# The order of three ScalarE and VectorE steps against DMA-fed weight casts, in a hybrid SSD and attention block

## What was changed

Three orders change; no instruction is added or taken away. (1) The Silu of the third tile (tile 2, `SUM_DT`) moves on ScalarE from the middle of step 3 to step 2, behind the copy of q and ahead of the cast of one more weight piece. (2) In each feed-forward block ScalarE's Silu comes ahead of the last of the block's casts (`late_hi`), not behind it. (3) VectorE's product likewise comes ahead of the last low half (`late_lo`). In the last block, which has two pieces, the high and low half of block 3's result now follow the first piece and not the second.

```diff
@@ ScalarE, q_moves
                     sc.copy(halves(q_tok[:]), ps[:, 6:8, :]).then_inc(S("q_in"), 1)
+                    tile_silu(SUM_DT)
                     hi(PIECE["q", KT - 1] + LEAD)
@@ ScalarE, the loop over tiles
-                tile_silu(i - 1)
+                if i != SUM_DT + 1:
+                    tile_silu(i - 1)
                 fill(MID[i])
@@ ScalarE, feed-forward
-                for m in range(pieces):
+                for m in range(pieces - 1):
                     late_hi(LPIECE["ffn", n, m] + LEAD2)
-                    if m == 1 and n >= 2:
+                    if m == min(1, pieces - 2) and n >= 2:
                         f_high(n - 2)
...
                 sc.activation(g_act[n % 2][:, 0:w], ps[:, 2 + 2 * (n % 2), 0:w], ACT.Silu, scale=stat[:, 11:12]
                               ).then_inc(S("g_done"), 1)
+                late_hi(LPIECE["ffn", n, pieces - 1] + LEAD2)
@@ VectorE, feed-forward
-                for m in range(pieces):
+                for m in range(pieces - 1):
                     late_lo(LPIECE["ffn", n, m] + LEAD2)
-                    if m == 1 and n >= 2:
+                    if m == min(1, pieces - 2) and n >= 2:
                         f_low(n - 2)
...
                 ve.scalar_tensor_tensor(f_tok[n % 2][:, 0:w], ps[:, 3 + 2 * (n % 2), 0:w], stat[:, 11:12], g_act[n % 2][:, 0:w],
                                         ALU.mult, ALU.mult).then_inc(S("f_done"), 1)
+                late_lo(LPIECE["ffn", n, pieces - 1] + LEAD2)
```

## What the kernel has to compute

```python
h = rmsnorm(x, pre_mix_norm)
z, xBC, dtf_raw, dtb_raw, q, k, v, gate_a, gate_b = split(h @ w_in)
xs, Bm, Cm = split(silu(depthwise_conv(xBC, conv_w, conv_b)))   # five taps
dt_f, dt_b = softplus(dtf_raw + dt_bias_f), softplus(dtb_raw + dt_bias_b)
y = bidirectional_ssd(xs, dt_f, dt_b, A_f, A_b, Bm, Cm) + D_skip * xs
y_ssd = rmsnorm(y * silu(z), ssd_norm) @ w_ssd_proj
y_attn = windowed_gqa(q, k, v, attn_sink) @ w_attn_proj
mix = (sigmoid(gate_a) * y_ssd + sigmoid(gate_b) * y_attn) @ w_out
x = x + rmsnorm(mix, post_mix_norm)
g, u = split(rmsnorm(x, pre_ffn_norm) @ w_ffn_in)               # 2816 columns each
x = x + rmsnorm((silu(g) * u) @ w_ffn_out, post_ffn_norm)
```

## Baseline

| what | value |
|---|---|
| time, median of 3 runs | 612.04 us (609.07 to 627.76) |
| profiled execution, its own time | 612.93 us |
| its span (core 2, the slowest) | 611.4 us |
| spans of cores 0 to 7 | 610.0, 607.2, 611.4, 597.2, 600.5, 607.6, 608.8, 605.7 us |
| mean granted TensorE clock, core 2 | 0.974 |
| PE busy | 577.5 us (94%) |
| DVE busy | 467.4 us (76%) |
| ACT busy | 341.5 us (56%) |
| POOL busy | 96.0 us (16%) |
| HBM, mean over the span | 160 GB/s |

### One profiled run, no edit

The page is one execution under the profiler, slowest core; times in us unless marked ns, Lnnn a source line. Parts: engine busy times, 40 slices in busy tenths (PEclk is TensorE's granted clock), DMA queues, the critical chain, the costliest instruction groups (busy, mean ns, idle before and its releaser), DMA issues.

```text
span 611.4 us, 8520 instructions; the slowest of 8 cores (597.2 to 611.4 us)
## 1 busy us (share of the span) xinstructions
PE 577.5 (94%) x2744; PEld 470.8 (77%) x2744; DVE 467.4 (76%) x597; ACT 341.5 (56%) x400; POOL 96.0 (16%) x89
## 2 busy tenths in 40 slices
PE   4989999979999999999999999999898899999795
PEld 2688887867887888788888888887676677888684
DVE  2889999686777766656687767787889887888892
ACT  3656264564835454452635554565768748776761
POOL 2000002762221041410311410131500000000000
PEclk9899999989999999999999999999799999999898
DMA  8963024822112112120247543445599999999950
GB/s 217 307 194 104 2 69 140 135 107 69 35 20 50 35 36 69 36 68 36 61 135 185 173 75 137 168 172 159 191 326 336 340 328 332 336 334 340 345 211 34
DMA packets 22157, 98.56 MB, mean 161 GB/s; under 512 B 2466, under 2 KB 2786, under 8 KB 16354
## 3 DMA queue, kind: packets, MB, share of 16 engines
q1 hardware_dynamic: 19730, 93.79, 46.4%
q10 hardware_dynamic: 2384, 4.23, 4.8%
HBM read 97.45 MB, written 0.56 MB: 160 GB/s over the span
## 4 chain that ended last, share of the span: by engine, by line
PE 77%; DMA 12%; DVE 5%; ACT 3%; issue 2%; SPq 0%; DVEq 0%; ACTq 0%
PE ps L1295 12%; PE ps L1297 12%; PE ps L1296 12%; PE ps L1303 8%; PE ps L1304 8%; PE ps L1306 8%; DMA lraw<-wp 6%; DMA wraw<-wp 4%; PE ps L1405 3%; PE ps L1419 2%; PE ps L1525 2%; PE ps L1545 2%; PE ps L1421 2%; PE ps L1438 1%; DVE xr L893 1%
## 5 line engine op out<-in xcount | busy, mean ns | idle before, releaser
L1295 PE MATMUL ps<-h_all,whi 128*128 128x512 f32 (+1 forms) x336 | 133.9, 399 | 1.1 <-DVE craw L944 1.1
L1297 PE MATMUL ps<-h_all,wlo 128*128 128x512 f32 (+1 forms) x336 | 130.5, 388 | 0.0
L1296 PE MATMUL ps<-h_all,whi 128*128 128x512 f32 (+1 forms) x336 | 130.4, 388 | 0.0
L1175 DVE TENSOR_TENSOR llo<-lraw,lhi 128x2048 fp32r<-128x2048 f32 x45 | 101.8, 2288 | 14.8 <-ACT lhi L766 14.4
L934 DVE SCALAR_TENSOR_TENSOR cacc<-praw,cols_sb,cacc 128x1024 f32<-128x1024 f32 x80 | 106.3, 1328 | 8.8 <-ACT cacc L563 0.5
L915 DVE TENSOR_TENSOR wlo<-wraw,whi 128x1024 fp32r<-128x1024 f32 x76 | 96.1, 1300 | 14.2 <-ACT whi L521 13.9
L766 ACT CAST lhi<-lraw 128x2048 fp32r<-128x2048 f32 x45 | 85.4, 1911 | 31.2 <-DMA lraw<-wp 27.5
L521 ACT CAST whi<-wraw 128x1024 fp32r<-128x1024 f32 x76 | 77.9, 1046 | 26.7 <-DMA wraw<-wp 26.6
L552 ACT COPY praw<-ps 128x512 f32<-128x512 f32 x40 | 23.4, 586 | 96.1 <-PE ps L1297 96.1
L1295 PEld LDWEIGHTS ps<-h_all,whi 128*128 128x128 f32 x336 | 63.4, 189 | 17.0 <-issue 5.1
L1297 PEld LDWEIGHTS ps<-h_all,wlo 128*128 128x128 f32 x336 | 63.3, 188 | 13.0
(11 more groups left out here) (236 smaller groups left out, 978.7 us busy)
## 6 DMA issues: line engine op xcount, KB each, us to landing
lraw<-wp SPq DMA_DIRECT2D x45, 1024.0 KB, 16.6
wraw<-wp SPq DMA_DIRECT2D x76, 512.0 KB, 5.0
seg<-cum_d ACTq DMA_DIRECT2D x16, 256.0 KB, 4.6
xr<-xt SPq DMA_DIRECT2D x4, 640.0 KB, 14.8
xr<-xt SPq DMA_DIRECT2D x4, 384.0 KB, 6.7
post<-post SPq DMA_DIRECT2D x2, 512.0 KB, 14.7
x_res<-x_own SPq DMA_DIRECT2D x1, 512.0 KB, 17.2
out<-result SPq DMA_DIRECT2D x2, 256.0 KB, 2.0
```

Of the source, the lines that this page charges most:

```text
L1175: ve.tensor_tensor(llo[m % RAW2][:], lraw[m % RAW2][:], lhi[m % RING2][:].bitcast(F32), ALU.subtract).then_inc(S("l_lo_done"), 1)
L1295: te.matmul(dst, wh[:, w], cols_(h_hi, k), start=k == 0, stop=False, skip_group_check=True)
L1296: te.matmul(dst, wh[:, w], cols_(h_lo, k), start=False, stop=False, skip_group_check=True)
L1297: ins = te.matmul(dst, wl[:, w], cols_(h_hi, k), start=False, stop=k == KT - 1, skip_group_check=True)
```

## Measured

The kernel needs nearly the same time, 0.47% less.

Over 20 runs each, the kernel before takes 610.72 us and the changed one 608.80 us (medians). The ratio is 0.9953, with a 95% interval of 0.9934 to 0.9971: faster by about 2.9 us, clear of zero though within 2%, where 7.5 us were forecast. In some executions of every kernel the cores of one die run at a lower clock, and ratios and means of cores here leave these executions out. The execution that was profiled, 605.5 us, is the fastest of the 20, and the one of before, 612.93 us, lies above its median, so the two profiles make the change look better than it is.

A forecast was written before the change was run, and what follows sets the result against it. TensorE sets the pace; core 2 could win 3.5 + 1.7 + 3.3 + 1.7 = 10.2 us, partly kept back by the slowest core, small waits and VectorE. Cores 6 and 2 end near 604 us; predicted 604.5 us, range 599 to 610.

The forecast's parts named there:

- up to 1 us: Share of the first win taken back because the decay Exp and the next tile's copy still wait for VectorE.
- low clock behind the second stop: TensorE after its feed-forward wait runs 4 us at clock 0.57, losing 1.7 us, which the change would win back.
- second stop: At 569.4 us TensorE waits 3.25 us to transpose a feed-forward product; the new order, about 3 us earlier, covers it.
- first stop: At 125.9 us TensorE waits 3.53 us for the third tile's Silu; moved into ScalarE's idle time, this is won.
- about a microsecond on core 6: Clock loss taken for each of core 6's waits of 3.1 and 2.3 us, so that it ends near 601.5 us.
- 1 to 2 us in small waits: Taken back behind the feed-forward wait: DMA busy 0.98 leaves casts only about one weight piece of lead on TensorE.
- bad case: Later casts with saturated DMA stop TensorE before each feed-forward block, six times about 1 us plus low clock: 615 us.

## Review

### Why the prediction was wrong

The forecast was a drop of 7.5 us, from 612.04 to 604.5 us; measured were about 2.9 us. Both stops were read rightly, and both are gone. The step that failed is the term "up to 1 us" for what VectorE takes back of the first win: most of that win came back, of 4.0 us all but 0.5 us (plus or minus 0.9) where this Silu was moved alone. The low clock behind the second stop was a second term too large.

- **The main cause, the first stop is paid back.** The forecast took TensorE's 3.5 us stop before the third tile's transposes, and a low clock behind it, as won but for "up to 1 us" that the decay Exp and the next copy, waiting for VectorE, would take back. In the mean of the profiled cores 4.0 us were indeed won up to the fourth tile's transposes, 2.6 us at the stop and 1.4 us behind it. But with this Silu moved alone the mean span fell by 0.5 us (plus or minus 0.9), and the whole change brought 0.6 us more than the feed-forward part alone (2.9 against 2.3 us). VectorE is TensorE's next limit: in the two steps behind the stop it works through four low halves, a convolution, a softmax and a second convolution with little slack. The start of that list did not move: on core 4 of the changed kernel it waits for GpSimd's weights (`wsel`), 3.42 us, as on core 2 of the kernel before (3.43 us).

The timeline of VectorE in the changed kernel, core 4:

```profile
123.00 0.69 DVE L1025 TENSOR_TENSOR xw<-ps,wsel 128x512 f32<-128x512 f32 x1 [3.42 <-POOL wsel L496]
...
124.41 5.76 DVE L918 TENSOR_TENSOR wlo<-wraw,whi 128x1024 fp32r<-128x1024 f32 x4
130.09 0.68 DVE L1037 TENSOR_TENSOR seg<-seg 128x512 f32<-128x512 f32 x1
```

So TensorE, earlier by the stop, waited instead: in the changed kernel's profile for the softmax's exponentials, 1.5 us in the mean of cores, and with this Silu moved alone for them and for later tiles' Silus, 2.3 us. That VectorE's list is what takes the win back is shown by shortening it: with two of the four taps of four tiles' convolutions left out, the same move brought 2.7 us (plus or minus 0.8) against the same lighter kernel without it.

The profiled executions differ in how much is left: counted from the second tile's transposes to the fifth's, 1.6 us of the 4.0 with this Silu moved alone, 1.8 and 2.5 us in two profiles of the changed kernel.

About half of the new wait has a cause of its own, which the forecast did not look for. A GpSimd operation (`seg`) that waits for its DMA now falls on a small step of VectorE's softmax on five of eight cores. The changed kernel, core 4, and then core 2, where the two do not meet:

```profile
151.09 1.73 DVE L1079 SCALAR_TENSOR_TENSOR soft<-soft,rows_sb 128x4 f32<-128x4 f32 x1
150.91 1.90 POOL L424 TENSOR_TENSOR seg<-seg,acum_own 128x1024 f32<-128x1024 f32 x1 [10.14 <-DMA seg<-cum_d]
...
149.01 0.16 DVE L1079 SCALAR_TENSOR_TENSOR soft<-soft,rows_sb 128x4 f32<-128x4 f32 x1
146.72 1.90 POOL L424 TENSOR_TENSOR seg<-seg,acum_own 128x1024 f32<-128x1024 f32 x1 [8.03 <-DMA seg<-cum_d]
```

Over the eight cores of this profile the same `soft` operation took 0.16 to 1.73 us, and on every core the wait for the exponentials is 0.7 to 0.8 us plus what `soft` took beyond 0.16 us (core 4: 0.7 + 1.57 = 2.3 us; core 2: 0.7 us). So 0.7 us of the 1.5 us in the mean come from the list itself and 0.8 us from this meeting, which in the kernel before only core 6 had. No run took the GpSimd operation out of the way, so what its removal would bring is not shown.

- **One core's low clock was taken for all.** The forecast added 1.7 us of low clock behind each stop, from the slowest core (4 us at 0.57 behind its 3.25 us feed-forward stop), and about a microsecond on core 6. Behind the feed-forward stops of 1.99 us on core 6 and 1.94 us on core 0 the clock was 1.00. The window of core 6, kernel before:

```profile
573.00:577.00 4.00, 4.00 (x19) 3.10 (x17) 3.19 (x4) 3.97 (x7) 0.00 (x0) 1.00 0.99 344
```

Of the eight cores of that profile only core 2 had a lower clock behind this stop. Behind the first stop the clock did fall (8 us at 0.80 on core 6), and the forecast's size was about right there: from the third to the fourth tile's transposes TensorE took 19.85 us in the mean of cores (18.5 us on core 4, which did not stop and kept its clock) and 18.45 us with the stop gone. These 1.4 us were paid back with the stop. The page TensorE: Matmul & The Clock Gate of the Trainium skill (section "What's actually happening") calls its clock state binary, 1.2 or 2.4 GHz; by that, 0.57 and 0.80 here are averages over stretches with a part at the lower level. The trace agrees: on core 2 of the kernel before, matmuls behind the first stop start 0.43 us apart and then 0.23 us.

- **The second stop held, and nothing took from it.** The forecast took back 1 to 2 us in small waits, as casts had only about one weight piece of lead with DMA busy 0.98 of the time. With the feed-forward part alone the mean span fell by 2.3 us (plus or minus 1.0), while the waits for the product had been 1.5 to 3.3 us by core, 2.3 us in the mean; the changed kernel's profile has this wait on no core, and a second profile of it on one, 0.4 us.

- **The starting time.** 612.04 us was the median of three runs, 610.72 us that of twenty. Against 610.72 us a level of 604.5 us is a drop of 6.2 us, so 1.3 us of the 7.5 us lie in the starting time alone.

- **The other side.** The forecast's bad case, a stop before each feed-forward block for casts that now come later, with 615 us, did not come: core 4 of the changed kernel has no wait over 1 us from 470 us to its end.

The Trainium skill says in PSUM — Partial Sum Buffer (section "Engine vs sequencer instructions") that ScalarE's, VectorE's and GpSimdE's queues are strictly first in, first out. The trace agrees: on core 2 of the kernel before, the third tile's Silu, whose input was ready at 118.5 us, stood behind a cast that could not start before 123.37 us for its DMA.

### What to carry to other kernels

A wait of the busiest engine is worth only the distance to its next limit. Before adding a removed wait to the sum, walk along the next steps and ask at each one when the second busiest engine will be ready, and whether what starts its list has moved too; a list that another wait anchors (here GpSimd's weights) stays where it is. An engine that comes earlier can also meet work that it used to miss, as VectorE's softmax met GpSimd's `seg` here. For a metric that is the slowest of several cores, read the wait and the clock behind it on all of them, and take the starting time from as many runs as there are.

### What the runs showed of the hardware

VectorE's convolution of the fifth tile, four operations with two inputs from SBUF, took 5.46 us on most cores, but 6.93 and 6.90 us on two cores with the third tile's Silu moved alone, and 7.09 us on one in the second profile of the whole change. In these kernels just these three had a GpSimd operation of 1.90 to 1.94 us beside it; with VectorE's decay minimum moved too, six cores had it, at 6.90 to 7.18 us. With the Silu moved alone, core 4 (two engines' timelines):

```profile
150.19 6.93 DVE L936 SCALAR_TENSOR_TENSOR cacc<-praw,cols_sb,cacc 128x1024 f32<-128x1024 f32 x4
...
151.36 1.90 POOL L424 TENSOR_TENSOR seg<-seg,acum_own 128x1024 f32<-128x1024 f32 x1 [12.66 <-DMA seg<-cum_d]
```

In the changed kernel, core 4, the convolution starts behind the GpSimd operation, which met the softmax ahead of it instead (1.73 us for `soft` in place of 0.16 us):

```profile
153.82 5.46 DVE L937 SCALAR_TENSOR_TENSOR cacc<-praw,cols_sb,cacc 128x1024 f32<-128x1024 f32 x4
...
150.91 1.90 POOL L424 TENSOR_TENSOR seg<-seg,acum_own 128x1024 f32<-128x1024 f32 x1 [10.14 <-DMA seg<-cum_d]
```

The meeting costs VectorE about 1.5 us (6.93 - 5.46). GpSimd's time stays at 1.90 us in these rows, but not always: with the decay minimum moved it was 2.4 to 2.7 us on three of the six cores. On core 4 of the changed kernel `soft` ends with the GpSimd operation, at 152.82 and 152.81 us. The GPSIMD Engine Reference of the Trainium skill (section "Specifications") names contention with VectorE instructions that have two SBUF inputs; the trace agrees, as the convolution and `soft` both have two such inputs. No experiment here isolated this cost. It lies in the chain that paid the win back.
